# Expert rows multiplied four at a time, and fetched two and four in turn

### Which function is being tuned?

```python
def peer_ffn(x2, peer_w_query, peer_keys1, peer_keys2, peer_u, peer_v):
    ...
    ts, j = lax.top_k(cand, PEER_TOPK)
    eidx = jnp.take_along_axis(cidx, j, axis=-1)
    g = jax.nn.softmax(ts, axis=-1)
    u = peer_u[eidx]
    v = peer_v[eidx]
    a = jax.nn.gelu(jnp.einsum('nd,nhed->nhe', x2, u).astype(jnp.float32), approximate=False)
    return jnp.einsum('nhe,nhed->nd', (g * a).astype(v.dtype), v)
```

### What was edited?

The multiply on TensorE takes `count` rows at once: it waits for all of them, and then issues the first half of each and the second half of each, each row into another group of 32 output partitions. The count is four in the first part of every tile's rows (those fetched ahead, and those that alternate with peer_u), and for all rows of the last prompt tile and the sample; it stays two where single peer_v gathers stand between peer_u. The alternation has two peer_u and then four peer_v gathers, where it had one and two. No matmul, gather or byte is added or removed.

```diff
-            for k in range(SLOW_U):
-                order += [("u", t, k), ("v", t - 1, done + 2 * k), ("v", t - 1, done + 2 * k + 1)]
+            for k in range(0, SLOW_U, 2):
+                order += [("u", t, k + j) for j in range(2)] + [("v", t - 1, done + 2 * k + j) for j in range(N_QUADS)]
...
+    def rows_at_once(v, i):
+
+        return N_QUADS if v >= LAST or i < EARLY_V[v] + 2 * SLOW_U else N_QUADS // 2
...
-        def expert_pair(v, i):
+        def expert_rows(v, i, count):
...
-            for k in (i, i + 1):
+            for k in range(i, i + count):
                 place, landed, _ = HOMES["v", v, k]
                 pe.wait_ge(row_in[place], landed)
             if i % N_QUADS == 0:
                 pe.wait_ge(diag_ready, quad + 1)
             for half in range(2):
-                for k in (i, i + 1):
+                for k in range(i, i + count):
...
-                    if number % 2:
-                        expert_pair(tile, number - 1)
+                    count = rows_at_once(tile, number)
+                    if number % count == count - 1:
+                        expert_rows(tile, number - count + 1, count)
```

### Where does the old version spend its time?

One profiled execution on the slowest core, in us unless ns is written; L12 is line 12 of the kernel. 1 busy time (PEld: TensorE's weight loads), 2 busy tenths in 40 slices (PEclk: granted clock), 3 DMA queues, 4 the chain that ended last, 5 costly groups with the idle time before them and its releaser, 6 DMA issues.

```text
span 2114.4 us, 19403 instructions
## 1 busy us (share of the span) xinstructions
PE 1437.6 (68%) x6117; PEld 572.3 (27%) x6117; DVE 1300.9 (62%) x3107; ACT 344.4 (16%) x907; POOL 1207.5 (57%) x1107
## 2 busy tenths in 40 slices
PE   7999999487975576677658677855344356666435
PEld 3554444233331114342112233411111012121101
DVE  4439963992168488866948766578289975113241
ACT  1510011112000262211016321100010002100000
POOL 1003453555566547866876766677576566336664
PEclk9999999798998785579779888998676568889869
DMA  8829998878989977998999889999999979979997
GB/s 300 317 81 322 327 378 320 286 250 289 322 306 344 375 241 253 352 335 305 343 400 339 315 307 367 340 367 367 326 352 357 372 255 390 371 256 355 372 370 291
DMA packets 207457, 682.73 MB, mean 323 GB/s; under 512 B 26901, under 2 KB 54933, under 8 KB 200787
## 3 DMA queue, kind: packets, MB, share of 16 engines
q0 software_dynamic: 157376, 581.67, 75.8%
q1 hardware_dynamic: 42971, 90.66, 12.0%
q10 hardware_dynamic: 7008, 9.17, 1.2%
HBM read 668.88 MB, written 12.94 MB: 322 GB/s over the span
## 4 chain that ended last, share of the span: by engine, by line
PE 30%; DVE 20%; issue 13%; POOL 10%; DMA 10%; another core or an unknown queue 9%; SPq 7%; ACT 1%; POOLq 0%; ACTq 0%; DVEq 0%
POOL rings L906 10%; DVE rings L2245 8%; PE acc L1820 7%; DMA rings<-peer_v,late 7%; PE acc L1380 7%; PE wide L1380 3%; DVE small L1884 2%; SPq L707 2%; PE bank L1524 2%; PE wide L1404 2%; PE acc L1347 2%; DVE uah L1887 2%; SPq L715 2%; DMA rings<-peer_u,late 2%
## 5 line engine op out<-in xcount | busy, mean ns | idle before, releaser
L906 POOL DMA_INDIRECT rings<-peer_u,late x544 | 612.9, 1127 | 453.9 <-DVE late L2245 183.1
L1820 PE MATMUL acc<-rings,z_stages 128*32 128x512 f32 x2048 | 560.0, 705 | 414.4 <-DMA rings<-peer_v,late 207.4
L906 POOL DMA_INDIRECT rings<-peer_v,late x544 | 586.0, 1077 | 341.7 <-PE acc L1820 143.8
L2245 DVE CUSTOM_DVE_ANT_0 rings<-rings,uah 128x1024 f32<-128x1024 f32 x288 | 347.0, 1224 | 158.7 <-DMA rings<-peer_u,late 144.5
L2245 DVE CUSTOM_DVE_ANT_0 rings<-rings,late 128x1024 f32<-128x1024 f32 x256 | 309.2, 1225 | 93.8 <-DMA rings<-peer_u,late 79.3
L1820 PEld LDWEIGHTS acc<-rings,z_stages 128*32 128x32 f32 x2048 | 120.2, 120 | 793.0 <-issue 786.1
L1380 PE MATMUL acc<-rings 128*128 128x512 f32 (+1 forms) x352 | 147.3, 569 | 0.0
L1293 ACT COPY z_stages<-late 128x4 f32<-128x4 f32 x136 | 26.2, 198 | 528.5 <-PE acc L1820 326.0
L1553 PE MATMUL wide<-z_stages,ident_s 128*128 128x512 f32 x96 | 56.5, 673 | 64.9 <-DVE z_stages L2090 35.7
L1667 PE MATMUL wide<-keep,soft_score 128*128 128x64 f32 x320 | 57.0, 332 | 41.8 <-ACT soft_score L1112 32.6
L1380 PEld LDWEIGHTS acc<-rings 128*128 128x128 f32 x352 | 62.5, 190 | 69.6 <-issue 69.4
(11 more groups left out here) (302 smaller groups left out, 1626.3 us busy)
## 6 DMA issues: line engine op xcount, KB each, us to landing
rings<-w_in SPq DMA_DIRECT2D x36, 1024.0 KB, 7.6
rings<-peer_u,late POOLq DMA_INDIRECT x544
rings<-peer_v,late POOLq DMA_INDIRECT x544
z_rows<-z_stages ACTq DMA_DIRECT2D x30, 256.0 KB
soft_score<-ln SPq DMA_DIRECT2D x6, 1024.0 KB
zt<-z_rows SPq DMA_DIRECT2D x2, 2596.0 KB
w_out_s<-w_out POOLq DMA_DIRECT2D x1, 4096.0 KB, 17.7
w_query_s<-w_query POOLq DMA_DIRECT2D x1, 4096.0 KB, 14.0
```

Source lines behind the costliest of these rows:

```text
L906: nc.gpsimd.indirect_dma_start(ring[:, place, :], None, table, offs).then_inc(row_in[place], 16)
L1820: last = nc.tensor.matmul(acc_v[QUAD * j:QUAD * (j + 1), half * BLK:(half + 1) * BLK], lone[:, quad % LONE, j, QUAD - 1 - m:2 * QUAD - 1 - m],
L2245: V.tensor_tensor_reduce(out=ring[:, place, :], in0=ring[:, place, :], in1=h, scale=1.0, scalar=0.0, op0=ALU.mult, op1=ALU.add, accum_out= ...
```

### How long did it take before?

| what | value |
|---|---|
| median of 3 (lowest, highest) | 2109.09 us (2100.86, 2111.25) |
| the profiled execution: its time, and span | 2116.25 us, 2114.4 us |
| PE, DVE, POOL busy | 1437.6, 1300.9, 1207.5 us |
| peer_v multiplies (L1820), all | 560.0 us, 2048 records |
| peer_v multiplies (L1820), 500 to 600 us | 49.21 us |
| peer_u dots (L2245) | 347.0 and 309.2 us |
| gathers (L906), POOL busy | 612.9 and 586.0 us |
| DMA share, GB/s, 1800 to 1900 us | 0.88, 311 |
| DMA, mean of the span | 323 GB/s |
| mean granted TensorE clock | 0.839 |

### Faster or slower?

New time over old: 1.0116, so slower.

The changed kernel takes 2135.9 us (median of 10, 2124.84 to 2166.61), beside 2115.54 us for the kernel before in the same comparison. The ratio is 1.0116, with a 95% interval of 1.0075 to 1.0157: slower by about 1.2%. Its profiled execution took 2150.91 us (span 2149.1 us), some 15 us above its median, so differences between single profiles are read stage by stage.

What follows compares the result with a forecast made beforehand. Where expert rows stream, gathers were taken to come close to the transfer engines' limit, DMA share 0.97, with PE holding them back in the first run. Gains of 13 and 5 us less 5 us gave 2096 us, range 2064 to 2124 us.

Steps and rivals of the forecast that it cites:

- the price of the loop in the end: Eight places of the end: 12.0 us for eight rows, 1.50 us a row against 1.43; 9 us over 128 rows, taken as +5.
- landings that would come sooner: In the end, less crowded transfers may land sooner; part of why the 9 us cost was taken as 5 us.
- The relief for runs at the low clock: In the end, low-clock runs at 1.8 us a row on PE get some back; part of taking 9 us as 5.
- The first run of peer_v rows: Run of 130 us around 500 to 600 us: freed PE lifts DMA share from 0.88 to 0.97, 13 us less.
- 1800 to 1900 us: This stretch has the same DMA share, 0.88, as the first run and gives perhaps 5 us.
- The mixed stages: Stages where eleven places still cover a quad; no gain or loss was counted.
- The rival named as the strongest: Mixed stages: holding four rows starves transfers, 0.05 us for each of some 900 rows, ending near 2130 us; slower overall had 0.23.

### Why was the prediction wrong?

The forecast was 2096 us, 13 us less than before; measured were 2135.9 us against 2115.54 us, a ratio of 1.0116 (1.0075 to 1.0157), on the other side and outside the range of 2064 to 2124 us.

**The main cause.** In the end of the kernel, from the first peer_v row of the last prompt tile on (gather 895, counted from 0), the ring has eight places, and TensorE waits for four landed rows before it multiplies any and frees their places together. That closes a loop of a quad, the multiply of four rows, on TensorE (3.73 us, at the low clock), four issues (3.73 us to the start of the last), 6.20 us to its landing, and small gaps: 14.04 us for eight rows, 1.76 us a row, where pairs took 1.44 (67.5 us for 47 gathers) at a DMA share of 0.97. The DMA share fell from 0.98 to 0.88 in 1910 to 1970 us, and the stretch from gather 895 to the end of the span grew from 340.4 to 385.5 us. With only the rows of this stretch put back to two at a time the kernel took 2089.84 us against 2135.9 for the whole change, a ratio of 0.9861 (0.9833 to 0.989) to the kernel before: the quads there cost 46 us, and the rest of the change gains. With the wait for four kept there, but the multiplies done as two pairs that took no longer than separate pairs, it took 2130.77 us, at a granted clock of 0.75 in those 60 us. So the wait for four brings the loss whatever the form of the multiply; the low clock, which comes with the wait, makes it larger.

**The step that failed: the price of the loop in the end.** The prediction had found that loop and sized it at 12.0 us for eight rows, 1.50 us a row, with 1.91 us for the multiply; it measured 14.04 us, with 3.73. The two terms outside TensorE were right (6.38 us were reckoned for the landing and 6.20 measured; three further issues at 1.24 us in both). Wrong was that the multiply would go on at full clock, 1.8 of the 2.0 us that were missing. Waiting for four rows and multiplying them in half the time leaves TensorE without work for 2.5 to 4.1 us before each quad; the granted clock was 0.52 there, close to its lower level of 1.2 GHz, where it had been 1.00, at 2.4 GHz, with pairs that waited 0.6 to 2.0 us. The quad then took 3.64 us, little less than the 3.82 us of two pairs at full clock. The Trainium skill, in "TensorE: Matmul & The Clock Gate", section "HAM oscillation — how this bites in real kernels", describes bursts of matmuls that are shorter than the DMA wait between them and so all start at the slow clock; the trace agrees in 1910 to 1968 us, where every quad waited 2.5 to 4.1 us for a landing and took 3.64 us. With filling matmuls of zeros in these gaps the quads that stayed at full clock came at 12.44 us for eight rows, and the kernel at 2123.71 us: the clock is 12 us of the 46 or more, since this run restored it only in part and its filling delayed some quads. An estimate from the three paces over 160 rows gives more: 1.76 - 1.55 is 34 us for the clock, 1.55 - 1.44 is 18 us for the wait itself, 51 in all beside the 46 measured. How the loss divides stays open between these figures. A second error made the first one weigh more: the prediction reckoned with 128 such rows and took 4 of its 9 us off for landings that would come sooner and for runs at the low clock that would gain. The stretch has 160 rows of peer_v in it, and the landings hardly came sooner.

**The relief for runs at the low clock did not come.** It was argued that pairs at 3.63 us hold the rate at 1.8 us a row, so that quads would help there. In the end there was hardly such a run: only two of 56 pairs on record there took more than 3 us, and the clock in 1910 to 1970 us was 1.00 with pairs, which kept TensorE busy for 39.2 of the 60 us.

**The first run of peer_v rows: right.** The forecast was 13 us less, because TensorE stands in the way of the transfers there. Gathers 128 to 207 took 131.3 us in place of 145.5, 14 us less; the DMA share in 500 to 600 us went from 0.88 to 0.97, its forecast ceiling, and VectorE did 27.3 us of work there in place of 13.9, so the front of tile 1 came on sooner too. With the new order but pairs the stage took 142.1 us, and in the six profiles with quads 130.7 to 135.6, so the quads are worth about 11 us. The clock stayed at 0.93 in 500 to 600 us. That the eleven places and the other work of TensorE kept the two ills of the end away is argued; no run took them away.

**1800 to 1900 us: wrong sign.** It was credited with 5 us, on the ground of its DMA share of 0.88. It lies in the part with eight places: the share fell to 0.82, and gathers 895 to 960 took 153.6 us in place of 141.7. With pairs in the end they took 137.9 us.

**The mixed stages: nothing forecast, and probably a gain.** The new alternation alone gives 0.9988 (0.9952 to 1.0024), and with the old alternation the loss is the same (1.0105). By the timed medians the quads outside the end are worth 27 us, more than the 11 us seen in the first run. The mixed stages (gathers 207 to 895) took 1153.7 and 1160.8 us in the two profiles with pairs, 1143.5 to 1146.1 us in four of the six with quads and 1162.4 and 1164.1 us in the other two, whose executions were 15 us above their medians. So most of the rest seems to be gained there, where the prediction counted nothing; single profiles do not show it. The rival named as the strongest, starved transfers in the mixed stages, did not come about: with quads kept in them the kernel was faster than before. Its 2130 us was near the measured time by luck, and it does not follow from its own terms: 0.05 us for each of 900 rows on top of 2096 us is 2141 us.

### What carries over to other kernels?

In a ring that feeds transfers, the number of buffers a consumer waits for at once must be set against the number of places: write down the loop (consume, issue what came free, land) and divide by the places; here 14.04 us over eight rows, 1.76 us a row, stood against the 1.41 us a row that the transfers had reached. Making a consumer faster where transfers bind gained nothing here, and TensorE lost its clock by it, so price it at its slow time there. Batch where the consumer is the bottleneck (the first run here) and keep small steps where the transfers are: the kernel with quads in the earlier tiles and pairs in the end was the fastest of all (2089.84 us).

### What did the runs show of the hardware?

- Four matmuls with 32 output columns each, into four groups of output partitions, run side by side: 16 records took 1.92 us at full clock, as long as the 8 records of two rows (1.91 us).
- The granted clock can change within one round of a loop: with eight filling matmuls, quads behind 4.1 to 4.3 us without work took 3.64 us and those right behind a filling 1.91 us, in turn, while the mean of 1900 to 2000 us read 0.81. The mean hides that the quads at half clock are those on the chain. The last gap alone does not tell a quad's clock: in the changed kernel two quads behind 1.45 and 1.49 us took 3.64 us, and one behind 3.18 us took 1.92 us.
- Sixteen matmuls of zeros behind each quad, from row 64 of the last prompt tile on, made the kernel 12 us faster than without them (2123.71 against 2135.9 us), and 23 of 38 quads ran at full clock where ten of 40 had.
- In the loop of the changed kernel (1934 to 1976 us) a gather of 512 KB needed 6.1 to 6.7 us from the start of its issue to its landing, though the DMA share was only 0.88.
